# The first weight chunk in two loads, one low half on GpSimd, the first product in bank 4

### What is the reference?

```python
def rms_norm(x, gain):
    x32 = x.astype(jnp.float32)
    y = x32 * lax.rsqrt(jnp.mean(x32 * x32, axis=-1, keepdims=True) + RMS_EPS)
    return (y * gain.astype(jnp.float32)).astype(x.dtype)
...
    proj = h @ w_in          # h: 256 x 1024, w_in: 1024 x 3080
    q, k, v, o, gates = jnp.split(proj, [qk, 2 * qk, 2 * qk + D_MODEL, 2 * qk + 2 * D_MODEL], axis=-1)
```

### What does the change do?

The first chunk (256 columns) is loaded by two transfers of 128 columns with a semaphore each (`w_first` for the first half). GpSimd makes the low half of the second piece and signals it through `lo_first`; VectorE skips that piece, and the count of `w_lo` for it is given together with the low half of the third piece, once GpSimd is done. The first product, `mlq0`, is written to bank 4 instead of bank 0, so that TensorE waits for two of the activations' low halves before it and not for three.

```diff
@@ fm @@
-                    pe.wait_ge(S["w_lo"], p.n + 1)
+                    if p.n == 1:
+                        pe.wait_ge(S["lo_first"], 1)
+                    else:
+                        pe.wait_ge(S["w_lo"], p.n + 1)
@@ TensorE @@
-            pe.wait_ge(S["n_lo"], 3)
-            fm("mlq0", X, 0)
+            pe.wait_ge(S["n_lo"], 2)
+            fm("mlq0", X, 4)
@@ ScalarE, hi_to @@
-                    if p.n == 0 or pieces[p.n - 1].of != p.of:
+                    if p.n == 0:
+                        act.wait_ge(S["w_first"], 16)
+                    elif p.n == 1 or pieces[p.n - 1].of != p.of:
                         act.wait_ge(S[f"w_raw{p.of % NRAW}"], 16 * (p.of // NRAW + 1))
@@ VectorE, lo_to @@
-                    dve.wait_ge(S["w_hi"], p.n + 1)
-                    dve.tensor_tensor(p.lo, p.raw, p.hi.bitcast(F32), ALU.subtract).then_inc(S["w_lo"], 1)
+                    if p.n == 2:
+                        dve.wait_ge(S["lo_first"], 1)
+                    if p.n != 1:
+                        dve.wait_ge(S["w_hi"], p.n + 1)
+                        dve.tensor_tensor(p.lo, p.raw, p.hi.bitcast(F32), ALU.subtract).then_inc(S["w_lo"], 2 if p.n == 2 else 1)
@@ VectorE @@
-            pair(q3[:, 0:2, :], "mlq0", 0, "mlq0")
+            pair(q3[:, 0:2, :], "mlq0", 4, "mlq0")
@@ GpSimd, after norm(0) @@
+            second = pieces[1]
+            pool.wait_ge(S["w_hi"], 2)
+            pool.tensor_tensor(second.lo, second.raw, second.hi.bitcast(F32), ALU.subtract).then_inc(S["lo_first"], 1)
@@ sync queue @@
-                sp.dma_start(c.view, c.src.rearrange("(k p) c -> p k c", p=128)).then_inc(S[f"w_raw{c.n % NRAW}"], 16)
+                src, sem = c.src.rearrange("(k p) c -> p k c", p=128), S[f"w_raw{c.n % NRAW}"]
+                if c.n == 0:
+                    sp.dma_start(c.pieces[0].raw, src[:, :, 0:128]).then_inc(S["w_first"], 16)
+                    sp.dma_start(c.pieces[1].raw, src[:, :, 128:256]).then_inc(sem, 16)
+                    continue
+                sp.dma_start(c.view, src).then_inc(sem, 16)
```

More of the change, by code:

```diff
@@ L26 @@
 h_A01m h_cp h_d h_e h_f h_m1 h_m2 h_n h_o h_q h_r h_sq h_z half_sq heads_T heads_a heads_d heads_n hg_act
[L27 to L32, removed]
+hn_r hn_sq hn_ss ho_r ho_sq ho_ss lo_first m2_act m2_dve mT_T mT_hi mT_lo m_T m_hi m_lo m_r m_sq m_x mem0_in0
+mem0_in1 mem1_in0 mem1_in1 mg mg0 ml_act ml_cols ml_dec ml_dve ml_hs ml_log ml_num ml_og ml_p ml_qk ml_z
+mlv_act mlv_dve mo_add mt n_T n_hi n_lo n_r n_sq n_x out pa_m pa_r pa_sq pool_step resid row_in0 row_in1
+row_in2 row_in3 row_in4 row_in5 sb_a sb_hi sb_k sb_ln sb_lo sb_q sb_sp sb_v sb_w sb_z sbv_act sbv_dve
+tm_first w_first w_hi w_lo w_raw0 w_raw1 w_raw2 w_used x_in0 x_in1 xe xm xo xo_hi xp xq xs xt xv xw ya_hi
+ya_lo yb_hi yb_lo z_T z_hi z_lo
 """
```

### What did one profiled run look like?

One profiled execution on the slowest core, in us unless ns is written; L12 is line 12 of the kernel. 1 busy time (PEld: TensorE's weight loads), 2 busy tenths in 40 slices (PEclk: granted clock), 3 DMA queues, 4 the chain that ended last, 5 costly groups with the idle time before them and its releaser, 6 DMA issues.

```text
span 1360.8 us, 17718 instructions
## 1 busy us (share of the span) xinstructions
PE 1323.0 (97%) x7353; PEld 1133.7 (83%) x7353; DVE 861.6 (63%) x992; ACT 703.8 (52%) x968; POOL 105.5 (8%) x173
## 2 busy tenths in 40 slices
PE   6999999999999999999999999999999999899998
PEld 6889897988888988779888888898777877778887
DVE  4466664766666644376576666767864565677776
ACT  4555554544444676754454444555554653544553
POOL 7000100100000100020100000101310002000000
PEclk9999999999999999989999999999999999999999
DMA  8644553555555543244365555544434444355552
GB/s 264 205 155 155 178 178 117 182 192 197 193 187 186 182 129 124 93 156 155 99 210 187 186 185 187 184 155 125 156 124 152 134 148 155 124 172 199 186 186 93
DMA packets 154785, 223.64 MB, mean 164 GB/s; under 512 B 6055, under 2 KB 106563, under 8 KB 154704
## 3 DMA queue, kind: packets, MB, share of 16 engines
q1 hardware_dynamic: 152912, 218.18, 48.2%
q0 software_dynamic: 1664, 4.27, 1.0%
q10 hardware_dynamic: 128, 0.05, 0.0%
HBM read 221.44 MB, written 1.05 MB: 164 GB/s over the span
## 4 chain that ended last, share of the span: by engine, by line
PE 83%; DVE 9%; ACT 5%; issue 2%; POOL 1%; DMA 1%; SPq 0%; POOLq 0%; DVEq 0%; ACTq 0%
PE ps L392 17%; PE ps L394 8%; PE ps L416 8%; PE ps L417 8%; PE ps L418 7%; PE ps L377 5%; PE ps L378 5%; PE ps L379 5%; PE ps L541 4%; PE ps L542 4%; PE ps L543 4%; DVE wlo L1529 4%; ACT whi L1038 2%; PE ps L441 1%; PE ps L468 1%
## 5 line engine op out<-in xcount | busy, mean ns | idle before, releaser
L1529 DVE TENSOR_TENSOR wlo<-raw,whi 128x1024 fp32r<-128x1024 f32 x412 | 498.4, 1230 | 333.1 <-ACT whi L1038 329.2
L1038 ACT ACTIVATE whi<-raw 128x1024 fp32r<-128x1024 f32 x412 | 423.5, 1050 | 286.7 <-PE ps L418 141.6
L392 PE MATMUL ps<-RR,whi 128*128 128x512 f32 x1056 | 367.3, 398 | 5.5 <-DVE ar L1649 2.9
L394 PE MATMUL ps<-RR,wlo 128*128 128x256 f32 x1056 | 274.1, 280 | 0.1
L416 PE MATMUL ps<-whi,RR 128*128 128x512 f32 x592 | 238.9, 404 | 5.1 <-DVE ar L2056 3.0
L417 PE MATMUL ps<-wlo,RR 128*128 128x512 f32 x592 | 232.2, 392 | 0.0
L418 PE MATMUL ps<-whi,RR 128*128 128x512 f32 x592 | 232.1, 392 | 0.0
L392 PEld LDWEIGHTS ps<-RR,whi 128*128 128x128 f32 x1056 | 191.9, 189 | 43.7 <-DVE ar L1649 3.6
L394 PEld LDWEIGHTS ps<-RR,wlo 128*128 128x128 f32 x1056 | 199.7, 189 | 12.5 <-DVE RR L1559 0.8
L377 PE MATMUL ps<-RR,whi 128*128 128x256 f32 x512 | 148.8, 291 | 7.4 <-DVE RR L1559 7.0
L378 PE MATMUL ps<-RR,whi 128*128 128x256 f32 x512 | 146.9, 287 | 0.0
(11 more groups left out here) (320 smaller groups left out, 1302.0 us busy)
## 6 DMA issues: line engine op xcount, KB each, us to landing
raw<-in_ffn_w_gate_up SPq DMA_DIRECT2D x44, 1024.0 KB, 5.0
raw<-in_ffn_w_down SPq DMA_DIRECT2D x33, 1024.0 KB, 4.9
raw<-in_w_in SPq DMA_DIRECT2D x28, 1024.0 KB, 5.0
raw<-in_ffn_w_up SPq DMA_DIRECT2D x22, 1024.0 KB, 5.0
raw<-in_xa_w_kv SPq DMA_DIRECT2D x16, 1024.0 KB, 5.2
raw<-in_ml_w_in SPq DMA_DIRECT2D x12, 1024.0 KB, 5.7
raw<-in_sb_w_qkv SPq DMA_DIRECT2D x12, 1024.0 KB, 5.1
raw<-in_xa_w_q SPq DMA_DIRECT2D x8, 1024.0 KB, 5.1
```

The costliest lines, as they stand in the source:

```text
L392: m = pe.matmul(two(ps[:, bank, :]), p.hi[:, k, :], XT2[:, k, :, :], start=k == 0, stop=k == 7)
L394: pe.matmul(ps[:, bank, 0:256], p.lo[:, k, :], X.h[:, k, :], start=False, stop=False)
L1038: act.activation(p.hi, p.raw, ACT.Copy).then_inc(S["w_hi"], 1)
L1529: dve.tensor_tensor(p.lo, p.raw, p.hi.bitcast(F32), ALU.subtract).then_inc(S["w_lo"], 1)
```

### How fast was the old version?

| what | value |
|---|---|
| median of 3 runs | 1362.43 us (1361.47 to 1362.52) |
| the profiled execution | 1362.48 us, span 1360.8 us |
| TensorE matmul busy | 1323.0 us, 97% of the span |
| VectorE busy | 861.6 us, 63% |
| ScalarE busy | 703.8 us, 52% |
| GpSimd busy | 105.5 us, 8% |
| mean granted TensorE clock | 0.992 |

### What was predicted before the run?

The prediction took TensorE to bound the kernel from its first product on. Savings of 1.2, about 0.5 and 0.7 us ahead of that product summed to 2.4 us, with the additions hidden, giving 1360.0 us, range 1358.9 to 1361.9.

### Faster or slower?

The kernel needs nearly the same time, 0.29% less.

The changed kernel took 1358.12 us (median of 8 runs, 1355.3 to 1359.62) beside 1362.25 us of the kernel before (8 runs, 1359.71 to 1362.52). The ratio is 0.9971, with a 95% interval of 0.9961 to 0.9982. Timed once more on another occasion it took 1358.31 us (11 runs) beside 1362.2 us (15 runs), ratio 0.9974 (0.9965 to 0.9983). The kernel is faster by 3.9 to 4.1 us, about 0.3%.

A forecast was written before the change was run, and what follows sets the result against it.

The forecast's parts named there:

- the 2.4 us of the earlier start: Chain ahead of TensorE's first product: 1.2, about 0.5 and 0.7 us removed, first product at about 11.8 us, not 14.17.
- That TensorE bounds the kernel from its first product on: After its 3.0 us wait nothing of note holds TensorE to 120 us, so every microsecond of earlier start reaches the end.
- The load in halves: First chunk's load: first half lands before 9.09 us, ScalarE's high halves move forward by up to 1.07 us; 0.7 us counted.
- One low half less on VectorE: Chain ahead of the first product: one of two weight low halves leaves VectorE, saving 2.45 / 2 = 1.2 us.
- the other bank: First product in another bank: one of three activation low halves leaves the chain ahead of it, saving about 0.5 us.
- GpSimd's low half of about 2.6 us, hidden: GpSimd subtracts 128x1024 elements from some 10.2 to 13 us; TensorE wants them only after 24 matmuls, near 16 us.
- The fourth chunk's load 4 us later, hidden: Load waits for the third piece's low half, goes out at about 16 us; its product comes after 30 us.
- The clock: TensorE: a shorter pause ahead of the first product might bring the full clock earlier, for some tenths of a microsecond.

### Why was the prediction wrong?

The prediction was 1360.0 us with a range from 1358.9; the kernel took 1358.12 us beside 1362.25 us. The main cause of the gain is that TensorE starts its first product 2.17 us earlier, at 12.00 us and not at 14.17, and loses only 0.2 to 0.4 us of it later. The rest of the 3.9 to 4.1 us is TensorE's clock: in two pairs of profiles, 1.0 and 2.1 us of it arose in the products right behind the start. The sum that gave 1360.0 us held the 2.4 us of the earlier start and nothing for the clock.

- That TensorE bounds the kernel from its first product on, so that an earlier start reaches the end: right. Between the start and 120 us TensorE waited for nothing new.
- The parts of the earlier start, 2.4 us for a first product at 11.8 us: nearly right, 2.17 us and 12.00 us. The load in halves was counted at 0.7 us. With one load again the start was 12.36 us, so the halves are worth 0.36 us: the first half landed 1.3 us earlier than the whole load had, but the second 0.5 us later, at 9.59 us, and the chain ran through that one. One low half less on VectorE was counted at 1.2 us; with it back there the start was 12.86 us, so GpSimd's part is worth 0.86 us. What is left, 2.17 - 0.36 - 0.86 = 0.95 us, belongs to the other bank, counted at 0.5 us, and to what the parts give only together; the bank was not run alone. In the kernel before, the second low half of the activations ended at 13.41 us and the third at 14.13, which puts the bank at some 0.7 us, an estimate.
- GpSimd's low half of about 2.6 us, hidden: right. It took 2.37 us, from 10.72 to 13.09 us, and TensorE wants it after 24 products, at 15.4 us. VectorE's first low half of the same size took 1.22 us. The Trainium skill, "GPSIMD Engine Reference", section "Elementwise — side-by-side cycle accounting", measures GpSimd at 1.96 times VectorE's time for a float32 addition of two tensors with 2048 elements per partition; the 2.37 us against 1.22 us here, 1.94 times, agree.
- The fourth chunk's load 4 us later, hidden: right. It went out at 16.7 us and not at 12.7, and ScalarE waited 5.65 us for it, but TensorE did not.
- The clock, put at "some tenths of a microsecond" and left out of the sum: this is the step that failed. It was worth 1.0 and 2.1 us. The product is the same instruction at a pace of 0.21 us with the low clock and 0.12 us with the full one, so a microsecond of low clock loses about (0.21 - 0.12) / 0.21 = 0.43 us. The two profiles of the kernel before have 3.4 and 5.9 us of it behind the first product, a loss of 1.5 and 2.5 us. The two of the changed kernel have 0.6 us and none, and lose 0.2 and 0.4 us to the activations' low halves, which the quicker products now overtake. The sum can be read off a copy of 128x16 columns on VectorE, at 54 to 59 us, which waits for TensorE. It came 57.54 - 54.36 = 3.18 us earlier in one pair of profiles and 58.63 - 54.33 = 4.30 us earlier in the other; the medians of the whole kernel say 4.1 and 3.9. The time of the first product plus 0.43 us for each microsecond of low clock gives this copy in all eight profiled starts: it comes 41.93 us behind that sum, to within 0.02 us, in the six where the quick products overtook nothing, and 0.2 and 0.4 us later in the two of the changed kernel.

Two runs show that this is the clock and not the loads. The changed kernel with only its first product held back, to 14.58 us, took 1362.22 us, ratio to the kernel before 1.0004 (0.9995 to 1.0013). In its profile it started 2.58 us later than the changed kernel and had the clock low for 6.1 us, and it gave everything back: 4.1 to 4.5 us by the ratios, which is 1.5 to 1.9 us more than the later start. The kernel before with twelve spare transposes ahead of its first product had the full clock from there on in its profile, and took 1359.54 us beside 1361.35 us, ratio 0.9988 (0.9979 to 0.9997), without any part of the change.

What stays open is what decides the moment at which the clock rises. It is not the pause alone, the idle stretch of TensorE between its transposes of x and its first product: with pauses of 0.78 and 1.25 us the clock stayed low for 4.6 and 4.4 us, with pauses of 0.47, 0.68 and 1.39 us it was up at once or after 0.6 us. Only in three of the eight starts was it up before the pause began, by the pace of TensorE's sixteen transposes of x just ahead of it. Of these, pauses of 0.68 and 1.39 us kept it and the one of 2.97 us, in the kernel before, lost it. In the other five it had not risen yet. The rise is also not fixed by the program, as it moved from 17.5 to 20.1 us between two executions of the same kernel. The Trainium skill, "TensorE: Matmul & The Clock Gate", section "What's actually happening", says that activity is observed in free-running windows which don't begin with the kernel, so that the number of slow products varies from run to run. The 17.5 and 20.1 us here agree with that. The same section of the Trainium skill puts the spread of the moment at about half a microsecond; the 2.6 us here are more, and the measurement decides. Two profiles of each kernel don't tell how often the changed one starts with the full clock, the more so as both of its profiles were the quickest executions of their groups. Nor is it shown that the later falls of the clock, in the last section, weigh alike in the two medians.

### What carries over to other kernels?

Where TensorE waits for nothing behind its first product, as here, the head start ahead of it is worth its full length, and the pace of the first products is part of it: read their spacing, and price a microsecond at half clock in such products at 0.43 us. A term of the clock that is a draw belongs in the range of a forecast with its whole size, here 0 to 2.6 us, as one profile of before shows only one draw. Spare transposes in an idle stretch of TensorE gave 1.8 us by the medians for two lines (0.4 to 2.9 us by the interval), and are worth trying when the start can't be moved.

### What did the runs show of the hardware?

The granted clock of these profiles is not to be trusted ahead of its first change. With the pause put back the products came 0.21 us apart up to 20.5 us, the slow pace, and yet the clock reads 1.00. The stretches of that kernel (start:end, us, TensorE busy and products that touch the stretch, granted clock, DMA share, GB/s), six or seven products at the slow pace and eleven at the full one:

```profile
18.00:19.00 1.00, 1.00 (x6) 1.00 0.88 171
...
20.00:21.00 1.00, 1.00 (x8) 1.00 1.08 384
21.00:22.00 1.00, 1.00 (x11) 1.00 1.10 350
```

Later stretches hold the other 4.0 us of the first pair of profiles. Compared instruction by instruction on VectorE, the changed kernel is 3.18 us ahead up to the copy at 57.54 us, 4.75 us at 70 us, 4.77 us at 607 us, 7.3 us at 634 us, and 7.2 us at the end. Both steps lie where the clock fell in the kernel before alone. Near 60 us, in a passage of small products, the clock fell in the kernel before; in the changed kernel it did not fall in its first profile but did in its second. The stretch from 50 to 70 us, and that from 590 to 620 us, in the kernel before:

```profile
50.00:70.00 20.00, 20.00 (x89) 0.91 0.40 133
...
590.00:620.00 30.00, 26.82 (x162) 0.89 0.51 175
```

in the first profile of the changed kernel:

```profile
50.00:70.00 20.00, 20.00 (x100) 1.00 0.49 160
...
590.00:620.00 30.00, 26.81 (x196) 1.00 0.56 190
```

and in its second:

```profile
50.00:70.00 20.00, 20.00 (x93) 0.91 0.45 144
```

where the stretch from 590 to 620 us reads 0.89 again.

So two executions of one program differ by such falls, and its times spread over 4.3 us (1355.3 to 1359.62 us in 8 runs) and 2.6 us (1357.48 to 1360.09 us in 11 runs). For a change of 0.2% the median of many runs is needed, and one profile of each kernel would have told a gain of 7.2 us where there are 4.

The two loads of 128 columns, in rows of 512 bytes, were complete when ScalarE went on at 9.59 us, against 9.09 us for the one load of 256 columns; the first half was there at 7.80 us.
